# State-space heads: the order of exponents and state rows, an off-diagonal score product, masks once per group, 64 columns

**Profiler page.** The page is one execution under the profiler, slowest core; times in us unless marked ns, Lnnn a source line. Parts: engine busy times, 40 slices in busy tenths (PEclk is TensorE's granted clock), DMA queues, the critical chain, the costliest instruction groups (busy, mean ns, idle before and its releaser), DMA issues.

```text
span 2089.0 us, 25920 instructions
## 1 busy us (share of the span) xinstructions
PE 1958.8 (94%) x9708; PEld 1589.8 (76%) x9708; DVE 1191.2 (57%) x1998; ACT 775.7 (37%) x1314; POOL 574.1 (27%) x428
## 2 busy tenths in 40 slices
PE   8998889899999999998899999999989879999997
PEld 6875657778887888756787887878846777888876
DVE  4455576662464462275764276363438768777776
ACT  3245452331242142383332233344333354433442
POOL 1122351200000020182300001043331436667740
PEclk9998699999999999999999999999998989999999
DMA  5331002552253222202354245221120222333334
GB/s 215 110 94 71 1 1 101 184 199 101 95 200 109 99 85 98 101 2 101 115 170 138 101 159 206 82 81 61 61 81 1 82 80 82 120 121 121 117 128 158
DMA packets 38952, 221.11 MB, mean 106 GB/s; under 512 B 5888, under 2 KB 6336, under 8 KB 18368
## 3 DMA queue, kind: packets, MB, share of 16 engines
q1 hardware_dynamic: 27184, 177.89, 23.9%
q0 software_dynamic: 11664, 41.80, 6.3%
HBM read 215.55 MB, written 2.10 MB: 104 GB/s over the span
## 4 chain that ended last, share of the span: by engine, by line
PE 77%; DVE 14%; POOL 2%; DMA 2%; ACT 2%; issue 2%; SPq 0%; POOLq 0%; ACTq 0%; DVEq 0%
PE G L408 37%; PE G L2325 6%; PE G L2234 5%; PE TR L2325 4%; PE OB L2325 4%; PE G L1510 2%; PE G L2255 2%; PE TR L408 2%; POOL weights_low L431 1%; PE OB L408 1%; PE OB L1469 1%; PE OB L1510 1%; PE TR L1510 1%; PE TR L2234 1%; PE OB L2234 1%
## 5 line engine op out<-in xcount | busy, mean ns | idle before, releaser
L408 PE MATMUL G<-xt_high,weights_high 128*128 128x512 f32 (+2 forms) x1288 | 478.3, 371 | 18.6 <-POOL xt_low L1226 5.8
L425 ACT ACTIVATE weights_high<-ring_sb 128x1024 fp32r<-128x1024 f32 (+1 forms) x312 | 321.5, 1037 | 432.3 <-PE OB L2325 151.1
L431 DVE TENSOR_TENSOR weights_low<-ring_sb,weights_high 128x1024 fp32r<-128x1024 f32 x204 | 250.2, 1231 | 399.8 <-ACT weights_high L425 391.3
L408 PE MATMUL G<-xt_low,weights_high 128*128 128x512 f32 (+2 forms) x1288 | 474.9, 369 | 0.0
L408 PE MATMUL G<-xt_high,weights_low 128*128 128x512 f32 (+2 forms) x1288 | 474.8, 369 | 0.0
L431 POOL TENSOR_TENSOR weights_low<-ring_sb,weights_high 128x1024 fp32r<-128x1024 f32 (+1 forms) x108 | 267.7, 2493 | 402.8 <-ACT weights_high L425 349.1
L408 PEld LDWEIGHTS G<-xt_high,weights_high 128*128 128x128 f32 (+1 forms) x1288 | 243.6, 189 | 61.5 <-issue 17.6
L408 PEld LDWEIGHTS G<-xt_high,weights_low 128*128 128x128 f32 (+1 forms) x1288 | 243.3, 189 | 40.4
L408 PEld LDWEIGHTS G<-xt_low,weights_high 128*128 128x128 f32 (+1 forms) x1288 | 243.6, 189 | 39.8
L2120 POOL DMA_DIRECT2D KS_sb<-ada x64 | 33.9, 531 | 501.5 <-DVE og_sb L2669 501.5
L1969 DVE SCALAR_TENSOR_TENSOR KS_sb<-G,cols_sb,KS_sb 128x441 f32<-128x441 f32 (+2 forms) x176 | 120.8, 686 | 73.6 <-ACT KS_sb L1725 73.6
(11 more groups left out here) (470 smaller groups left out, 3641.4 us busy)
## 6 DMA issues: line engine op xcount, KB each, us to landing
ring_sb<-chunks SPq DMA_DIRECT2D x156, 1024.0 KB, 4.8
KS_sb<-ada POOLq DMA_DIRECT2D x64, 512.0 KB, 4.3
ring_sb<-slabs SPq DMA_DIRECT2D x3, 2048.0 KB, 7.8
X_sb<-x SPq DMA_DIRECT2D x4, 512.0 KB, 5.9
rows_sb<-ln_gain POOLq DMA_DIRECT2D x4, 512.0 KB, 4.9
rows_sb<-ln_bias POOLq DMA_DIRECT2D x4, 512.0 KB, 5.7
out<-X_sb SPq DMA_DIRECT2D x4, 512.0 KB, 4.9
table_sb<-table SPq DMA_DIRECT2D x1, 1146.0 KB, 15.8
```

Source lines behind the costliest of these rows:

```text
L408: mm = nc.tensor.matmul(out, lhsT=a, rhs=b, start=(3 * i + j == 0), stop=(3 * i + j == n - 1))
L425: nc.scalar.activation(Wh[:, n % 4, c], raw_quarter(Q)[:, c], ACT.Copy).then_inc(w_hi, 1)
L431: tt_(out=Wl[:, n % 4, c], in0=raw_quarter(Q)[:, c], in1=Wh[:, n % 4, c], op=ALU.subtract).then_inc(w_lo, 1)
```

**Old kernel.**

- time, median of 3: 2091.59 us (2089.18 to 2093.61)
- profiled execution: 2090.66 us, span 2089.0 us
- TensorE (PE) busy: 1958.8 us, 94%
- VectorE (DVE) busy: 1191.2 us, 57%
- ScalarE (ACT) busy: 775.7 us, 37%
- GpSimd (POOL) busy: 574.1 us, 27%
- chain that ended last: PE 77%, DVE 14%, POOL 2%, DMA 2%, ACT 2%

**Computes.**

```python
A = dA.reshape(b, nc, SSD_CHUNK, h).transpose(0, 3, 1, 2)
A_cs = jnp.cumsum(A, axis=-1)
Lmat = jnp.exp(segsum(A))
y_diag = jnp.einsum("bclhn,bcshn,bhcls,bcshp->bclhp", C, B, Lmat, X)
...
y_off = jnp.einsum("bclhn,bchpn,bhcl->bclhp", C, states, jnp.exp(A_cs))
return (y_diag + y_off).reshape(b, L, h, p), final_state
...
y_f, s_f = ssd_chunked(x32 * dt[:, :, 0, :, None], dA[:, :, 0], bm, cm, init_f)
y_b, s_b = ssd_chunked(rev(x32 * dt[:, :, 1, :, None]), rev(dA[:, :, 1]), rev(bm), rev(cm), init_b)
return y_f + rev(y_b), s_f, s_b
```

**Change tried.** The exponents of the first head come before the state rows. The first group's rows are used in two pairs, around the first head; the second group's rows are made in two pairs, behind the first and the second head's products, and used in the second head. The score product covers three pieces of 512 elements, which leave out the diagonal tiles; for those, scores times both masks are made once for each group, and one product of 1024 elements for each head replaces the two mask products. It waits for the diagonal exponentials, while the off-diagonal product waits for the others alone. TensorE multiplies with the head's own 64 columns. Two broadcasts of gates (gb) come later.

```diff
@@ -1210,12 +1215,24 @@
             return wide[:, 4 + b // 4, (b % 4) * P:(b % 4 + 1) * P]
 
         def DFB(h):
-            return (kb[:, 0, :], kb[:, 1, :]) if h % 2 == 0 else (XT[:, 0, :], XT[:, 1, :])
+            return kb if h % 2 == 0 else XT[:, 0:2, :]
 
         def diagonal(m):
 
             a = m[:, 0, 0:P]
             return bass.AP(tensor=a.tensor, offset=a.offset, ap=[list(a.ap[0]), [S + P, TT], [1, P]])
+
+        def diagonal_twice(m):
+
+            a = m[:, 0, 0:P]
+            return bass.AP(tensor=a.tensor, offset=a.offset, ap=[list(a.ap[0]), [0, 2], [S + P, TT], [1, P]])
+
+        def off_diagonal(m):
+
+            a = m[:, 0, P:P + 1]
+            return bass.AP(tensor=a.tensor, offset=a.offset, ap=[list(a.ap[0]), [S + P, TT - 1], [1, S]])
+
+        masked_scores = XT[:, 2:4, :].rearrange("p x (a b) -> p x a b", a=TT)
 
 
         def modulated_low(eng, tt_, stage, t):
@@ -1433,12 +1450,10 @@
                         pe.wait_ge(s_twoa, A2.of(f"g0{j}"))
                     P2.do(f"g{g}{j}", mm_(G[j][:, :], lhsT=xbcT[:, 4 + g, j * P:(j + 1) * P], rhs=xbcT[:, 6 + g, :], start=True, stop=True))
 
-            pe.wait_ge(s_twoa, A2.of("st1"))
-            for g in range(2):
-                for t in range(TT):
-                    if g or t >= 2:
-                        pe.wait_ge(s_two, V2.of(f"yo{g if t >= 2 else 0}{(t - 2) % 4}b"))
-                    P2.do(f"yo{g}{t}", mm_(TR[t % 2][:, :], lhsT=xbcT[:, 6 + g, t * P:(t + 1) * P], rhs=STATE[:, g, :], start=True, stop=True))
+            def state_rows(g, t):
+                if g or t >= 2:
+                    pe.wait_ge(s_two, V2.of(f"yo{g if t >= 2 else 0}{(t - 2) % 4}b"))
+                P2.do(f"yo{g}{t}", mm_(TR[t % 2][:, :], lhsT=xbcT[:, 6 + g, t * P:(t + 1) * P], rhs=STATE[:, g, :], start=True, stop=True))
 
             def decay_rows(h):
                 if h >= 2:
@@ -1453,6 +1468,9 @@
 
             decay_rows(0)
             decay_rows(1)
+            pe.wait_ge(s_twoa, A2.of("st1"))
+            for t in range(TT):
+                state_rows(0, t)
             for h in range(8):
                 if h < 6:
                     decay_rows(h + 2)
@@ -1460,18 +1478,22 @@
                 if h >= 2:
                     pe.wait_ge(s_two, V2.of(f"ya{h - 2}"))
                 M = MB[h % 2]
-                c = slice(h // 2 * P, (h // 2 + 1) * P)
+                c = slice(h * HD, (h + 1) * HD)
                 for t in range(TT):
                     T_ = slice(t * P, (t + 1) * P)
                     terms = [(M[:, j, T_], (XF if j < t else XB)[:, j, c]) for j in range(TT) if j != t]
-                    terms += [(DFB(h)[0][:, T_], XF[:, t, c]), (DFB(h)[1][:, T_], XB[:, t, c])]
+                    terms += [(DFB(h)[:, 1, T_], XF[:, t, c]), (DFB(h)[:, 0, T_], XB[:, t, c])]
                     for n, (a, b) in enumerate(terms):
-                        m = mm_(OB[h % 2][:, t * P:(t + 1) * P], lhsT=a, rhs=b, start=(n == 0), stop=(n == len(terms) - 1))
+                        at = t * P + h % 2 * HD
+                        m = mm_(OB[h % 2][:, at:at + HD], lhsT=a, rhs=b, start=(n == 0), stop=(n == len(terms) - 1))
                 P2.do(f"y{h}", m)
-                if h in (0, 2):
-                    for q in (h, h + 1):
-                        pe.wait_ge(s_twog, G2.of(f"db{h // 2}"))
-                        if h:
+                if h < 2:
+                    state_rows(1, 2 * h)
+                    state_rows(1, 2 * h + 1)
+                elif h in (2, 4):
+                    for q in (h - 2, h - 1):
+                        pe.wait_ge(s_twog, G2.of(f"db{q // 2}"))
+                        if q >= 2:
                             pe.wait_ge(s_twoa, A2.of(f"gb{q - 2}"))
                         else:
                             pe.wait_ge(s_two, V2.of("yo13b"))
@@ -1686,8 +1708,8 @@
                 A2.do(f"of{h}", m)
                 act.wait_ge(s_two, V2.of(f"dm{h}"))
                 A2.do(f"ed{h}", ac(diagonal(M), qb[:, h % 2, :].rearrange("p (a b) -> p a b", a=TT), ACT.Exp))
-                if h in (1, 3):
-                    for q in (h - 1, h):
+                if h in (3, 5):
+                    for q in (h - 3, h - 2):
                         act.wait_ge(s_twop, P2.of(f"gb{q}"))
                         A2.do(f"gb{q}", ac(gbc[:, q * 512:(q + 1) * 512], TR[q % 2][:, :], ACT.Copy))
             for n in range(4):
@@ -1854,17 +1876,23 @@
                     dve.wait_ge(s_twoa, A2.of(f"xt{t}"))
                     V2.do(f"x{'fb'[x]}{t}", tt(out=heads_(dst[:, t, :], 8), in0=heads_(XS[:, t, :], 8),
                                               in1=over(dtt[:, t, 8 * x:8 * x + 8], 8, HD), op=ALU.mult))
-            dve.wait_ge(s_twoa, A2.of("ecs"))
-            for g in range(2):
-                for t in range(TT):
-                    dve.wait_ge(s_twop, P2.of(f"yo{g}{t}"))
-                    y = heads_(Y[:, t, g * 256:(g + 1) * 256])
-                    if g or t:
-                        own(f"yo{g if t else g - 1}{(t - 1) % 4}c")
-                    V2.do(f"yo{g}{t}a", tt(out=y, in0=heads_(TR[t % 2][:, 0:256]), in1=over(ecs[:, t, 4 * g:4 * g + 4], 4, HD), op=ALU.mult))
-                    V2.do(f"yo{g}{t}b", tt(out=heads_(ogf[:, 0:256]), in0=heads_(TR[t % 2][:, 256:512]), in1=over(ecs[:, t, 8 + 4 * g:12 + 4 * g], 4, HD), op=ALU.mult))
-                    own(f"yo{g}{t}b")
-                    V2.do(f"yo{g}{t}c", tt(out=y, in0=y, in1=heads_(ogf[:, 0:256]), op=ALU.add))
+            def state_out(g, t, last):
+
+                dve.wait_ge(s_twop, P2.of(f"yo{g}{t}"))
+                y = heads_(Y[:, t, g * 256:(g + 1) * 256])
+                V2.do(f"yo{g}{t}a", tt(out=y, in0=heads_(TR[t % 2][:, 0:256]), in1=over(ecs[:, t, 4 * g:4 * g + 4], 4, HD), op=ALU.mult))
+                own(last)
+                V2.do(f"yo{g}{t}b", tt(out=heads_(ogf[:, 0:256]), in0=heads_(TR[t % 2][:, 256:512]), in1=over(ecs[:, t, 8 + 4 * g:12 + 4 * g], 4, HD), op=ALU.mult))
+                own(f"yo{g}{t}b")
+                V2.do(f"yo{g}{t}c", tt(out=y, in0=y, in1=heads_(ogf[:, 0:256]), op=ALU.add))
+
+            def masked(g):
+
+                dve.wait_ge(s_twoa, A2.of(f"g{g}3"))
+                if g:
+                    own("dr3")
+                V2.do(f"sk{g}", tt(out=masked_scores, in0=diagonal_twice(SC[:, g, :, :]),
+                                   in1=table[:, where["lower"][0]:where["upper"][1]].rearrange("p (x b) -> p x b", x=2).unsqueeze(2).to_broadcast([P, 2, TT, P]), op=ALU.mult))
 
             def head_out(h):
                 y = Y[:, :, h * HD:(h + 1) * HD]
@@ -1877,7 +1905,8 @@
 
                 q = [qb[:, h % 2, :].rearrange("p (a b) -> p a b", a=TT), ogf.rearrange("p (a b) -> p a b", a=TT)]
                 dve.wait_ge(s_twop, P2.of(f"rw{h}"))
-                own(f"dm{h - 1}" if h else "yo13c")
+                if h:
+                    own({1: "yo01c", 2: "yo03c", 3: "yo13c"}.get(h, f"dm{h - 1}"))
                 if h >= 2:
                     dve.wait_ge(s_twoa, A2.of(f"ed{h - 2}"))
                 for x, name in enumerate(("da", "db")):
@@ -1907,19 +1936,33 @@
 
             squares = tiles(24, 26).rearrange("p (t n) -> p t n", t=TT)
             diagonal_exponents(0)
+            masked(0)
+            dve.wait_ge(s_twoa, A2.of("ecs"))
+            state_out(0, 0, "dm0")
+            state_out(0, 1, "yo00c")
             for h in range(8):
                 if h < 7:
                     diagonal_exponents(h + 1)
                 M = MB[h % 2]
+                dve.wait_ge(s_twoa, A2.of(f"of{h}"))
+                V2.do(f"mm{h}", tt(out=off_diagonal(M), in0=off_diagonal(M), in1=off_diagonal(SC[:, h // 4, :, :]), op=ALU.mult))
                 dve.wait_ge(s_twoa, A2.of(f"ed{h}"))
-                V2.do(f"mm{h}", tt(out=M[:, :, :], in0=M[:, :, :], in1=SC[:, h // 4, :, :], op=ALU.mult))
-                own(f"mm{h}")
+                own(f"sk{h // 4}")
                 if h >= 2:
                     dve.wait_ge(s_twop, P2.of(f"y{h - 2}"))
-                for x, (name, mask) in enumerate((("df", "upper"), ("dr", "lower"))):
-                    V2.do(f"{name}{h}", tt(out=DFB(h)[x].rearrange("p (a b) -> p a b", a=TT), in0=diagonal(M),
-                                           in1=tab(mask).unsqueeze(1).to_broadcast([P, TT, P]), op=ALU.mult))
-                if h:
+                V2.do(f"dr{h}", tt(out=DFB(h).rearrange("p x (a b) -> p x a b", a=TT), in0=diagonal_twice(M), in1=masked_scores, op=ALU.mult))
+                if h == 0:
+                    state_out(0, 2, "dm1")
+                    state_out(0, 3, "yo02c")
+                elif h == 1:
+                    for t in range(TT):
+                        state_out(1, t, f"yo1{t - 1}c" if t else "dm2")
+                elif h == 2:
+                    head_out(0)
+                    head_out(1)
+                else:
+                    if h == 3:
+                        masked(1)
                     head_out(h - 1)
```

(16 more changed lines are left out.)

**Predicted.** The prediction took VectorE and TensorE to take turns on the chain of waits. A lead of 10 us, less 5 lost, plus 0.4 from shorter products, gave about 5.5 us saved: 2086 us, range 2078 to 2091.

**After the run.** The edit cost 1.8% of the run time.

| | before | after |
|---|---|---|
| time, median of 4 | 2090.65 us (2089.18 to 2093.61) | 2128.82 us (2127.69 to 2132.58) |
| profiled execution's span | 2089.0 us | 2130.9 us |
| TensorE busy | 1958.8 us | 1997.2 us |
| VectorE busy | 1191.2 us | 1186.3 us |
| mean granted TensorE clock | 0.964 | 0.942 |

The ratio is 1.0184, with a 95% interval of 1.017 to 1.0198. VectorE works 4.9 us less, and TensorE is busy for 38.4 us more, with as many instructions as before.

A forecast was written before the change was run, and what follows sets the result against it.

The forecast's parts named there:

- 4.3 us for the products of a head: Heads' products on TensorE: forty 64-column passes, about 0.1 us each, take 4.3 us a head instead of 4.66.
- The way to the other side: Heads' products stay at the slow clock, 6.5 us each; heads TensorE-bound at 8.4 us, about 2096 us; slowdown over 0.2%: 0.08.
- The start of the lead: Before the first head's products: VectorE's work from 1563 ends at about 1574, so they start 10 us earlier.
- its remainder: At the last head: the lead of 10 us falls to about 5, and its products end 0.4 us sooner.
- a wait of VectorE of 5 us: Second group's last two state rows queue behind the second head's products; VectorE stands some 5 us until they come.
- the heads at TensorE's pace: After VectorE's wait, TensorE sets the heads' pace: row broadcasts of 1.9 us and forty passes for the products.
- VectorE's sizes: Score product 2.28 to 1.71 us a head, two 0.69 masks to one of about 1.2; net VectorE saving about 3.6 us.

**Why the prediction was wrong.**

Two things were changed that can be taken apart: the products' width, and the rest (the order of exponents and state rows, the off-diagonal score product, the masks). Each kernel's way from the end of the last score product to the end of the last head's products, from the chains of waits of the four kernels:

| | 128 columns | 64 columns |
|---|---|---|
| order, score product and masks of before | 1562.17 to 1638.57: 76.4 us | 1561.88 to 1675.75: 113.9 us |
| order, score product and masks of the change | 1563.49 to 1645.29: 81.8 us | 1562.87 to 1678.42: 115.6 us |

**The main cause is that the products of 64 columns keep TensorE at 1.2 GHz.** With nothing but the 64 columns changed, the kernel went from 2092.03 to 2130.92 us, a ratio of 1.019 (1.0162 to 1.0219); the whole change had 1.0184 (1.017 to 1.0198). With everything but the 64 columns it had 1.0023 (1.0008 to 1.0038). In the changed kernel the granted clock averages 0.53 from 1611.33, where the third head's products start, to 1678.42, where the last head's end, with TensorE busy without a gap; in the kernel before it is 1.00 from the second head on.

**The step that failed is 4.3 us for the products of a head.** The prediction took a pass of 64 columns for hardly shorter than one of 128, about 0.1 us, and forty of them for 4.3 us. The duration of a pass was right at the full clock: 0.112 us with either width. But the full clock was taken for granted from the second head on, without a reason. It did not stay: the passes took 0.21 us, a head's products 8.8 and its row broadcasts (its cumulative sums spread over the partitions) 3.7, 12.5 us together, where the kernel before had 4.66 and 1.91, 6.57 together. The price came from four passes of 64 columns amid wider products at 195.7 us, in a microsecond at a granted clock of 0.90; they show how long a pass takes there, and not what forty in a row do to the clock. Narrowing shortened no pass, so there was nothing to win.

The Trainium skill, in "TensorE: Matmul & The Clock Gate", section "Part 1: The HAM clock gate", has the clock go by how busy TensorE has been, with half rate for an idle engine and full rate after sustained activity. The trace of the kernel before agrees for its products of 128 columns: the first head's begin at 0.50, and the clock is 1.00 before they end. The trace of the changed kernel does not agree for the narrow ones: its last three heads were 25.79 us of passes without a gap, and the clock stayed at 0.50. What in the narrow passes withholds the clock was not tried further.

**The way to the other side was seen and sized too small.** The prediction named it: products that stay at the slow clock, 6.5 us each, 8.4 us a head, 2096 us, with a chance of 0.08 for a slowdown by over 0.2%. The 6.5 us came from the first head of the kernel before, which ran partly at the full clock already (0.72 on average from 1585 to 1590), and the broadcasts were left at 1.9. A head at the slow clock throughout takes 8.8 + 3.7 = 12.5.

**The start of the lead was right, its remainder was not.** The prediction had the first head's products 10 us earlier, a wait of VectorE of 5 us for state rows queued behind the second head's products, the heads at TensorE's pace from there, and 5 us left at the end. With 128 columns put back, the first head starts 13.5 us behind the last score product (1576.97 less 1563.49) and not 22.0 (1584.14 less 1562.17): a lead of 8.5. VectorE then stands for 5.44 us. But the third head starts 2.8 us behind the kernel before (41.5 us against 38.7, 1600.89 less 1562.17), and the last products end 5.4 us behind it. Two things were left out. GpSimd's gate products, now beside the third head's preparation, stretched two VectorE steps from 0.69 and 1.75 to 2.33 and 3.44 us, 3.3 us more; in the kernel before they had stretched one, to 2.32, and hardly a second (0.87). And the third head did not go at TensorE's pace: TensorE stood for 8.83 us while VectorE worked off the moved rounds, and then took 6.92 us for that head's products instead of 4.66, with a clock of 0.50 by then.

The Trainium skill, in "SBUF — State Buffer", section "Who interferes with whom", has a VectorE instruction with two SBUF inputs contend with a GpSimd instruction that reads SBUF. The trace agrees: both stretched steps read two SBUF tiles, and both overlap GpSimd's products of 4.19 us. No run moved these products away, so that they are the cause of the stretch is argued and not shown.

With 128 columns and all of the second group's state rows behind the first head, the wait of 5.44 us goes and the kernel takes 2091.2 us, at a ratio of 1.0003 (0.9993 to 1.0013). So the rows' place accounts for most of the 5 us lost with 128 columns: some 4 by the medians, with intervals that just overlap. The lead is still not kept. In the profiled execution, the fastest of twelve and with the first head at the full clock, the last products end 75.2 us behind the last score product, only 1.2 less than before: the chain from 1565.00 to 1592.89 is VectorE's, which now does the moved rounds there, with the two stretched steps, and the third head's products still take 6.33 us.

**VectorE's sizes were right, and nothing of them shows in the time.** The off-diagonal product took 1.75 us (1.71 was forecast) and the joint mask product 1.22 (about 1.2). But with 128 columns a head without gate broadcasts takes 4.66 + 1.91 = 6.57 us of TensorE in the new order too (1615.60 to 1622.17), as in the old one (1594.32 to 1600.89). VectorE's saving lands beside that. Later, where the chain of before runs over VectorE (1616.34 to 1633.84), two gate broadcasts moved there (1.79 us) stand in its place: from the fourth head's products to the last head's it is 24.6 us before (1609.25 to 1633.84) and 25.0 with 128 columns put back (1615.60 to 1640.56).

**What to carry to other kernels.**

Before a matmul is made narrower, its passes at the present width and at the new one are compared: where the pass does not get shorter, the useless columns cost nothing, and here the clock came with them, on which 37.5 us hang (113.9 less 76.4). A forecast for TensorE needs two prices, one at each granted clock, and a look at every kind of work that the change makes narrower or rarer. When steps are moved forward on one engine, what stands in the queue behind them on the other engine is followed to its end, and so is the work of a third engine that the move sets free.

**What the runs showed of the hardware.**

- The granted clock fell from 1.00 to 0.50 while TensorE had passes of 64 columns back to back and was never idle, twice in the changed kernel (second head, 1591 to 1594 us, and fourth head, 1625 to 1629) and once with 64 columns alone (1627 to 1630); in the changed kernel it came back in the 512-column products that follow the heads (passes 0.43 us apart at 1678.75, 0.23 from 1681.09 on).
- At one clock a float32 pass of 64 columns takes as long as one of 128: 0.112 us at 1.00 for both, 0.21 at 0.50 for both (with 128 columns put back, the passes from 1578.41 to 1579.26 take 0.85 us for four).
- VectorE steps with two inputs in SBUF took 2.33 and 3.44 us in place of 0.69 and 1.75 while GpSimd's products ran (1597.57 to 1601.76); that these were the cause was not tried.
